# Attention's value product with the probabilities as the stationary operand, and heads turned back by transposes

### Which function is being tuned?

```python
def _attend(q, k, v):              # per block of queries
    s = jnp.einsum('bqhd,bkhd->bhqk', qblk, k).astype(jnp.float32) * ATTN_SCALE
    p = jax.nn.softmax(s, axis=-1).astype(v.dtype)
    return jnp.einsum('bhqk,bkhd->bqhd', p, v)

def _layer(x, mod, p, ctx_ckv=None, ctx_kr=None, rope=None):
    h = _rms(x, p['g_attn_pre']) * (1.0 + scale_a) + shift_a
    proj = h @ p['w_in']                    # q_lora 256, kv_lora 128, k_rope 32, sgu u 512, v 512
    ...
    attn = _attend(q, k, val)               # 8 heads, keys 96 wide, values 64 wide
    sgu = _sgu(u, v, ...)
    mix = jnp.concatenate([attn, sgu], axis=-1) @ p['w_o']
    x = x + gate_a * _rms(mix, p['g_attn_post'])
    h = _rms(x, p['g_ffn_pre']) * (1.0 + scale_f) + shift_f
    f = jnp.square(jax.nn.relu(h @ p['w_ff1'])) @ p['w_ff2']      # hidden 4096
    return x + gate_f * _rms(f, p['g_ffn_post'])
```

### What was edited?

The probabilities become the stationary operand, 128 queries at a time, and one head's 64 value columns with a single column of ones stream through: 8 products of 65 columns per step where S had 2 of 512 and P0 and P1 4 of 256. Tokens now lie on partitions with their sums beside them; VectorE takes the reciprocal of 4 columns and multiplies 4 x 64 elements per head into a tile attn. Each pair of heads is turned back to catT by four transposes and a copy on ScalarE: three pairs inside the attention, the fourth among the next group's projections, for P1 in the MLP behind its second ff1. The output projection and some MLP weight transfers wait on the turns. Vt has the layout 8 x 66.

```diff
-    Vt = put("S", 0, "Vt", [128, 10, 4, 192], BF16)
+    Vt = put("S", 0, "Vt", [128, 10, 8, 66], BF16)
-    rec = [put("T", 6 + 2 * i, "rec%d" % i, [128, 512], F32) for i in range(2)]
+    attn = put("T", 6, "attn", [128, 4, 512], BF16)
+    inv = [small("inv%d" % i, [128, 4], F32) for i in range(2)]
...
-              "P0": [[], [], q_[0:2] + [("K", (0, 0))], ...
+              "P0": [[], [], q_[0:2] + [("t", 3), ("K", (0, 0))], ...
...
-             "P0": ["oo", "offf", "offf", "sffs", "sfffs", "off", "oo", "oo"],
-             "P1": ["o", "o", "os", "os", "os", "ops", "opp", "oopp"]}
+             "P0": ["oo", "offf", "offf", "tsffs", "sfffs", "toff", "oo", "too"],
+             "P1": ["o", "o", "os", "tos", "os", "tops", "opp", "toopp"]}
...
+        def turn(g, p):                                        # TensorE
+            b = bank_of("t", g, p)
+            claim(b, ("t", g, p))
+            for h in (2 * p, 2 * p + 1):
+                pe.wait_ge(*acc_bank(g, h).out_dve.at(("acc", g, h)))
+            for t in range(4):
+                mm = pe.transpose(b.ap.bitcast(BF16)[:, t * 128:(t + 1) * 128], attn[:, t, p * 128:(p + 1) * 128], ident_bf[:, :])
+            mm.then_inc(b.full.mark(("t", g, p)))
...
-                        pe.wait_ge(*acc_bank(g, 7).out_dve.at(("acc", g, 7)))
+                        pe.wait_ge(*bank_of("t", g, 3).out_act.at(("t", g, 3)))
...
                 if g == "S":
                     for j in range(2):
-                        kt = 2 * i + j
-                        mm = pe.matmul(b.ap, Vt[:, kt, h // 2, lo:lo + 128], PT[n % 3][:, j * 512:(j + 1) * 512], start=kt == 0, stop=kt == 9)
+                        for t in range(4):
+                            mm = pe.matmul(b.ap[:, 66 * t:66 * t + 65], PT[n % 3][:, j * 512 + t * 128:j * 512 + (t + 1) * 128], Vt[:, 2 * i + j, h, 0:65], start=i + j + t == 0,
+                                           stop=i + j == 5, skip_group_check=True)
                 else:
-                    for j in range(4):
-                        s = j // 2
-                        mm = pe.matmul(b.ap[:, s * 256:(s + 1) * 256], Vt[:, j, h // 2, lo:lo + 128], PT[n % 3][:, j * 256:(j + 1) * 256], start=j % 2 == 0, stop=j % 2 == 1)
+                    for t in range(4):
+                        for j in range(2):
+                            lo = (t // 2 * 2 + j) * 256 + t % 2 * 128
+                            mm = pe.matmul(b.ap[:, 66 * t:66 * t + 65], PT[n % 3][:, lo:lo + 128], Vt[:, t // 2 * 2 + j, h, 0:65], start=j == 0, stop=j == 1, skip_group_check=True)
...
+        def turn(g, p):                                        # ScalarE
+            b = bank_of("t", g, p)
+            act.wait_ge(*b.full.at(("t", g, p)))
+            act.activation(out=catT[CAT[g]][:, p, :], in_=b.ap.bitcast(BF16)[:, 0:512], func=AF.Copy).then_inc(b.out_act.mark(("t", g, p)))
...
-            def reciprocal(h):
-                o = (h % 2) * 64
-                b = acc_bank(g, h)
-                act.wait_ge(*b.full.at(("acc", g, h)))
-                act.activation(out=rec[h % 2][o:o + 64, :], in_=b.ap[64 - o:128 - o, :], func=AF.Ln).then_inc(rec_act.mark((g, h, "ln")))
-                act.wait_ge(*rec_act.at((g, h, "ln")))
-                act.activation(out=rec[h % 2][o:o + 64, :], in_=rec[h % 2][o:o + 64, :], func=AF.Exp, scale=-1.0).then_inc(rec_act.mark((g, h)))
...
             def normalise(h):                                  # VectorE
-                o = (h % 2) * 64
                 b = acc_bank(g, h)
-                dve.wait_ge(*rec_act.at((g, h)))
-                dve.tensor_tensor(out=catT[CAT[g]][o:o + 64, h // 2, :], in0=b.ap[o:o + 64, :], in1=rec[h % 2][o:o + 64, :], op=ALU.mult).then_inc(b.out_dve.mark(("acc", g, h)))
+                sums = b.ap[:, 0:264].rearrange("p (t d) -> p t d", d=66)
+                dve.wait_ge(*b.full.at(("acc", g, h)))
+                if h >= 2:
+                    dve.wait_ge(*acc_bank(g, h - 2).out_dve.at(("acc", g, h - 2)))
+                dve.reciprocal(out=inv[h % 2][:, :].unsqueeze(2), in_=sums[:, :, 64:65]).then_inc(inv_dve.mark((g, h)))
+                dve.wait_ge(*inv_dve.at((g, h)))
+                dve.tensor_tensor(out=attn[:, :, h * 64:(h + 1) * 64], in0=sums[:, :, 0:64], in1=inv[h % 2][:, :].unsqueeze(2).to_broadcast([128, 4, 64]), op=ALU.mult).then_inc(
+                    b.out_dve.mark(("acc", g, h)))
...
         pool.wait_ge(*acc_bank("P1", 7).out_dve.at(("acc", "P1", 7)))
         w2_dma(3)
+        pool.wait_ge(*bank_of("t", "P1", 3).full.at(("t", "P1", 3)))
         w1_dma(4)
```

More of the change, by code:

```diff
@@ L153, in build_program @@
     bnv = small("bnv", [128, 4, 6], F32)
-    assert const_at[0] <= REGION["GF"], const_at[0] - REGION["CONST"]
     rows = put("GF", 0, "rows", [98, 128], F32)
@@ L222, in build_program @@
     gv = put("U", 0, "gv", [128, 4, 512], F32)
-    Vt = put("S", 0, "Vt", [128, 10, 4, 192], BF16)
+    Vt = put("S", 0, "Vt", [128, 10, 8, 66], BF16)
     PT = [put("T", 2 * i, "PT%d" % i, [128, 1024], BF16) for i in range(3)]
-    rec = [put("T", 6 + 2 * i, "rec%d" % i, [128, 512], F32) for i in range(2)]
+    attn = put("T", 6, "attn", [128, 4, 512], BF16)
+    inv = [small("inv%d" % i, [128, 4], F32) for i in range(2)]
     otmp = [put("U", 4 * i, "otmp%d" % i, [128, D], F32) for i in range(2)]
     junk = put("W", 0, "junk", [128, 1024], BF16)
+    assert const_at[0] <= REGION["GF"], const_at[0] - REGION["CONST"]
     X1_AT = [("S", 6), ("S", 10), ("V", 0), ("V", 4)] + [("B", 4 * t) for t in range(4)]
@@ L271, in build_program @@
     stats_act = sig("stats_act")
-    rec_act = sig("rec_act")
+    inv_dve = sig("inv_dve")
     prep_dve = sig("prep_dve")
@@ L303, in build_program @@
                     V_[8:10] + [("K", (0, 512)), ("K", (0, 1024))]],
-              "P0": [[], [], q_[0:2] + [("K", (0, 0))], q_[2:4] + V_[0:1], q_[4:6] + [("K", (1, 0))], q_[6:8] + V_[1:2], [("K", (2, 0))] + V_[2:3], [("K", (3, 0))] + V_[3:4]]}
+              "P0": [[], [], q_[0:2] + [("t", 3), ("K", (0, 0))], q_[2:4] + V_[0:1], q_[4:6] + [("K", (1, 0))], q_[6:8] + V_[1:2], [("K", (2, 0))] + V_[2:3], [("K", (3, 0))] + V_[3:4]]}
     BESIDE["P1"] = BESIDE["P0"]
@@ L349, in run @@
             pass
-    WEAVE = {"S": ["m", "k", "m", "k", "k", "m", "", "m", "s", "s", "m", "ks", "m", "ks", "f", "m", "kf", "m", "f", "f", "m", "kf", "m", "kf", "f", "m", "kf", "m", "f", "f",
-                   "m", "f", "m", "f", "", "m", "", "m", "f", ""],
-             "P0": ["oo", "offf", "offf", "sffs", "sfffs", "off", "oo", "oo"],
-             "P1": ["o", "o", "os", "os", "os", "ops", "opp", "oopp"]}
+    WEAVE = {"S": ["m", "k", "m", "k", "k", "m", "", "m", "s", "s", "m", "ks", "tm", "ks", "f", "m", "kf", "m", "f", "f", "m", "kf",
+                   "tm", "kf", "f", "m", "kf", "m", "f", "f", "m", "f", "tm", "f", "", "m", "", "m", "f", ""],
+             "P0": ["oo", "offf", "offf", "tsffs", "sfffs", "toff", "oo", "too"],
+             "P1": ["o", "o", "os", "tos", "os", "tops", "opp", "toopp"]}
     def weave(g, n, parts):
@@ L369, in side_banks @@
             contents[g]["s"] = [[("sgu", g, k)] for k in range(4)]
+            contents[g]["t"] = [[("t", g, p)] for p in range(3)]
             n = 0
@@ L387, in bank_of @@
             return F[i[1]]
+        if kind == "t" and i[0] == 3:
+            return F[0] if g == "P1" else beside({"S": "P0", "P0": "P1"}[g], "t", 3)
         if kind == "h2":
             return F[i[0] % 2]
-        return Q[7] if g == "P0" or kind == "sgu" else Q[4 + i[0] % 4]
+        return Q[7] if g == "P0" or kind in ("sgu", "t") else Q[4 + i[0] % 4]
     def acc_bank(g, h):
@@ L567, in projections @@
                         pe.matmul(q.ap, ckvT(g)[:, k * 128:(k + 1) * 128], w_uvl_bf[:, :], start=True, stop=True).then_inc(q.full.mark(("V", g, k)))
+                    if kind == "t":
+                        turn(full_before(g), 3)
                     if kind == "K":
@@ L601, in out_proj, with turns @@
             yield
+        def turns(g):
+            for p in range(3):
+                turn(g, p)
+                yield
         def attention(g):
             steps = steps_of(g)
-            parts = {"S": {"m": mods(), "k": late_keys(g), "s": sgu(g), "f": front("P0")}, "P0": {"o": out_proj("S"), "s": sgu(g), "f": front("P1")},
-                     "P1": {"o": out_proj("P0"), "s": sgu(g), "p": prep_first()}}[g]
+            parts = {"S": {"t": turns(g), "m": mods(), "k": late_keys(g), "s": sgu(g), "f": front("P0")}, "P0": {"t": turns(g), "o": out_proj("S"), "s": sgu(g), "f": front("P1")},
+                     "P1": {"t": turns(g), "o": out_proj("P0"), "s": sgu(g), "p": prep_first()}}[g]
             def scores(n):
@@ L641, in values @@
                     claim(b, ("acc", g, h))
-                lo = (h % 2) * 64
                 pe.wait_ge(*S[n % 2].out_act.at(("s", g, n)))
@@ L720, in pe_program @@
                 ff1(sg, fc)
+                if sg == 0 and fc == 1:
+                    turn("P1", 3)
```

(11 more changed lines are left out.)

### Where does the old version spend its time?

How to read it: one execution, slowest core, us unless ns; L and a number is a source line. 1 busy time by engine, 2 the same in 40 slices (tenths; PEclk the granted TensorE clock), 3 DMA queues, 4 the chain that set the end, 5 groups by cost and what they waited for, 6 DMA issues and landing times.

```text
span 712.5 us, 12117 instructions; the slowest of 8 cores (703.1 to 712.5 us)
## 1 busy us (share of the span) xinstructions
PE 581.7 (82%) x3847; PEld 354.0 (50%) x3913; DVE 325.4 (46%) x681; ACT 322.2 (45%) x669; POOL 41.4 (6%) x84
## 2 busy tenths in 40 slices
PE   0034696886988796976899999999999999999994
PEld 0024342333444452433456666666667666666662
DVE  4823668442467657756453253234225225325223
ACT  4116265577567835578435234333324414423222
POOL 8022000010010000010101000000000000000000
PEclk9999798899999989999899999999999999999998
DMA  7999950389538034181999900001001001001001
GB/s 189 158 216 162 231 90 0 64 132 228 109 55 201 0 60 79 60 178 20 165 164 173 184 32 36 1 2 60 2 1 60 2 1 60 1 1 60 1 1 59
DMA packets 15275, 58.78 MB, mean 82 GB/s; under 512 B 3196, under 2 KB 4976, under 8 KB 11248
## 3 DMA queue, kind: packets, MB, share of 16 engines
q0 software_dynamic: 9504, 48.32, 35.5%
q1 hardware_dynamic: 5712, 9.70, 4.6%
HBM read 86.80 MB, written 6.95 MB: 132 GB/s over the span
## 4 chain that ended last, share of the span: by engine, by line
PE 61%; DMA 15%; DVE 8%; issue 7%; ACT 7%; POOL 1%; DVEq 0%; ACTq 0%; POOLq 0%
PE ps L708 21%; PE ps L694 20%; DMA wmA<-w_mod 6%; DMA wmB<-w_mod 5%; DMA w<-w_ff 4%; PE ps L598 4%; PE ps L483 3%; PE ps L533 2%; PE ps L436 2%; PE ps L539 1%; PE ps L551 1%; PE ps L469 1%; ACT PT L936 1%; PE ps L647 1%; PE ps L630 1%
## 5 line engine op out<-in xcount | busy, mean ns | idle before, releaser
L694 PE MATMUL ps<-h2T,w 128*128 128x256 bf16 x1536 | 196.3, 273 | 3.2 <-ACT rl L961 1.4
L708 PE MATMUL ps<-w,hid 128*128 128x512 bf16 x727 | 185.6, 379 | 2.2
L694 PEld LDWEIGHTS ps<-h2T,w 128*128 128x128 bf16 x1536 | 149.5, 98 | 58.6 <-issue 5.8
L1403 DVE TENSOR_TENSOR hid<-rl 128x256 bf16<-128x256 f32 x192 | 80.7, 423 | 182.1 <-ACT rl L961 175.2
L961 ACT ACTIVATE rl<-ps 128x256 f32<-128x256 f32 x192 | 73.5, 384 | 189.4 <-PE ps L694 181.2
L708 PEld LDWEIGHTS ps<-w,hid 128*128 128x128 bf16 x768 | 73.4, 98 | 56.2
L936 ACT ACTIVATE PT<-ps 128x1024 bf16<-128x1024 f32 x56 | 56.6, 1020 | 11.1 <-PE ps L630 10.6
L598 PE MATMUL ps<-w_o_bf,catT 128*128 128x512 bf16 x182 | 47.6, 406 | 1.2 <-DVE h2T L1364 0.6
L426 PE MATMUL ps<-sT,wmA 128*128 128x2 bf16 x128 | 4.4, 165 | 40.1 <-DMA wmA<-w_mod 26.9
L598 PEld LDWEIGHTS ps<-w_o_bf,catT 128*128 128x128 bf16 x192 | 19.8, 104 | 21.9 <-issue 5.8
L1376 DVE TENSOR_TENSOR catT<-ps,rec 64x512 bf16<-64x512 f32 x24 | 16.5, 687 | 28.4 <-ACT rec L932 28.3
(11 more groups left out here) (255 smaller groups left out, 676.4 us busy)
## 6 DMA issues: line engine op xcount, KB each, us to landing
w<-w_ff POOLq DMA_DIRECT2D x16, 1024.0 KB, 15.8
wmB<-w_mod POOLq DMA_DIRECT2D x8, 1024.0 KB, 14.4
wmA<-w_mod POOLq DMA_DIRECT2D x4, 1024.0 KB, 29.7
xfP<-xp POOLq DMA_DIRECT2D x8, 512.0 KB, 26.1
xfO<-xs POOLq DMA_DIRECT2D x4, 512.0 KB, 9.3
xfS<-xs POOLq DMA_DIRECT2D x4, 512.0 KB, 45.0
w_o_bf<-w_o POOLq DMA_DIRECT2D x1, 2048.0 KB, 17.5
x<-xs POOLq DMA_DIRECT2D x4, 512.0 KB, 17.6
```

What stands on the lines that cost most here:

```text
L694: mm = pe.matmul(b.ap[:, 0:256], w1[fc // 4][:, kc, (fc % 4) * 128:(fc % 4 + 1) * 128], h2T[sg % 2][:, kc, :], start=kc == 0, stop=kc == 7)
L708: mm = pe.matmul(b.ap, hid[r][:, i * 128:(i + 1) * 128], w2[fc // 4][:, fc % 4, half * 512:(half + 1) * 512], start=fc == 0, stop=fc == 31)
L1403: dve.tensor_tensor(out=hid[n % NH][:, :], in0=rl[fc % 2][:, :], in1=rl[fc % 2][:, :], op=ALU.mult).then_inc(hid_dve.mark((sg, fc)))
```

### What were the times without the change?

| stretch of core 0, us | what | PE busy | DVE busy | ACT busy | granted clock | DMA share |
|---|---|---|---|---|---|---|
| 124 to 166 | attention S | 33.26 | 17.93 | 29.55 | 0.94 | 0.66 |
| 166 to 210 | attention S | 37.63 | 20.43 | 27.23 | 0.92 | 0.56 |
| 236 to 284 | attention P0 | 36.06 | 31.59 | 27.53 | 0.89 | 0.27 |
| 305 to 348 | attention P1 | 32.32 | 23.68 | 30.89 | 0.88 | 0.62 |
| 348 to 400 | MLP, first tokens | 51.63 | 21.50 | 22.21 | 1.00 | 1.02 |
| 450 to 700 | MLP | 247.20 | 82.54 | 83.63 | 1.00 | 0.05 |

### What was expected?

No engine was taken as full in the attention stages; part of each is a chain from score to normalisation. Gains of 5 us in the first stage and 4 in each prompt stage, less 3, gave 10 us: 711 us, between 703 and 719.

### Did it help?

Run time went down by 1.0%.

The change took 713.08 us (median of 4 runs, 712.56 to 714.97), the kernel before beside it 720.49 us: ratio 0.9898, 95% interval 0.9856 to 0.994. The profiled execution of the change took 713.21 us, its slowest core a span of 712.1 us. Times of many executions here are medians of all of them, while the ratios and their intervals leave out those in which cores of the chip ran at a lower granted clock.

A forecast was written before the change was run, and what follows sets the result against it.

The forecast's parts named there:

- The side and the range: Whole kernel: faster by over 1% at 0.62, within 1% 0.31, slower by over 1% 0.07; between 703 and 719 us.
- the sum: Whole kernel: first attention stage 5 us, prompt stages 4 us each, less 3 us added, 10 us gained.
- The chain in the prompt stages: Prompt attention: ScalarE's logarithm and exponential lie on the path before the normalisation; removing them gains 4 us per stage.
- The gain in the latents' attention: First attention stage, 124 to 210 us: 5 us less, with mod-weight transfers hiding half of TensorE's saving there.
- TensorE's saving: Value products in the attention stages: 0.15 us less in each of 56 steps, 8 us of work.
- The cost of the value products: Attention steps: eight products of 65 columns take about 0.45 us with the tail, where two of 512 take 0.59.
- the way to 733 us: Value products: stationary changes do not hide, 448 products cost 134 ns each; TensorE 60 us, not 34. Slower by over 1%: 0.07.
- The turns: 12 turns beside other work, each four transposes (0.39 us) and a ScalarE copy (about 0.6 us); 3 us with later weight release.
- the later release of the MLP weights: MLP weights are released later, behind the last turn; counted within the 3 us added.

### Why was the prediction right, and which of its terms were not?

**The main cause.** The kernel is faster because ScalarE's logarithm and exponential for the softmax's reciprocal are gone from the two prompt stages, where they stood in ScalarE's row in front of a head's normalisation and of the next exponential. The change took 712.38 us where the kernel before took 717.78 (ratio 0.9931); with the reciprocal left out of the kernel before (VectorE multiplies by ones instead) it took 712.54 us (0.9935); with two ScalarE copies of that size put back into the change 717.99 us (1.0011). The two attention stages of the prompts went from 44.4 to 41.3 and from 38.6 to 37.3 us, to 41.2 and 35.6 us without the reciprocal, and to 45.9 and 39.0 us with the pair put back. Whether the pair's time on ScalarE or its place in the chain counts more was not tried apart.

**Forecast and measurement.** Forecast were 711 us, 10 us less, from 5 us in the latents' attention, 4 in each prompt stage, less 3 for the turns. Measured were 713.08 against 720.49 us in the first timing (ratio 0.9898, 0.9856 to 0.994) and 5 us less in the second. The side and the range held; the sum was too large, about twice what many runs show. That 711 lies so near to 713 us is in part luck: the stages give about 4 us (3.1, 1.3 and 0.9 less, 1.0 more in the MLP), and some 3 us of the first timing's 7.4 are not in them.

- *The chain in the prompt stages: right in kind, too large in size, and half of it read off the wrong wait.* The two stages were put at 4 us each, with TensorE's 9.0 us of waits for the accumulator bank as the sign that the reciprocal lies on the path; they gave 3.1 and 1.3 us. One wait of 4.9 us, more than half of the 9.0, is not the reciprocal's: it lies in the first prompt stage, where the normalisation stands in VectorE's row behind the normalisation of the next group's projections, and it is 4.8 us with only the reciprocal left out and 5.2 us with the change. As the mean of eight cores the bank waits fell from 5.9 to 5.7 us in the first prompt stage and from 3.0 us to none in the second. So the 3.1 us of the first came mostly otherwise. As far as the traces show it, the pair no longer held up other work: on one core an exponential that stood behind the pair on ScalarE started 1.0 us after its scores before and 0.1 us in the change, and TensorE's waits for other work of VectorE fell by 1.7 us. In the second prompt stage leaving out only the reciprocal gave 3.0 us, the change 1.3. The change also has the turns there (transposes and copies that bring pairs of heads back), and the granted clock in this stage was 0.85 with the change and 0.90 without the reciprocal and the turns; which of the two takes the difference was not tried alone.
- *The gain in the latents' attention: the step that failed.* It was put at 5 us, with the modulation-weight transfers hiding half of TensorE's saving. They hid nearly the whole gain: the stage went from 83.2 to 82.3 us. Counted from its first exponential the change is 3.1 us ahead at step 16 and level at step 27 of 40 (57.3 us in both). TensorE came sooner to products whose weights were still on the way, and waited 7.0 instead of 4.2 us for them (mean of eight cores). With the last six of these transfers cut to a quarter of their bytes this stage took 72.3 us with the change and 81.0 us in the kernel before: the saving is there, 8.7 us, once the transfers are out of the way. How it divides between the reciprocal and the products was not tried.
- *A second cost, which the prediction did not have: the clock.* On one core, after a wait of 5.86 us for the weights a pair of score products took 1.04 us instead of 0.60, at a granted clock of 0.50, the lower of the two levels of 2.4 and 1.2 GHz. The Trainium skill, "TensorE: Matmul & The Clock Gate", section "HAM oscillation — how this bites in real kernels", describes how waits for DMA between bursts of products drop TensorE to half its clock; the trace of this core agrees, with the 1.04 and 0.60 us. Over the eight cores the mean granted clock in the latents' attention fell from 0.94 to 0.87 of full speed, and came back to 0.95 with the small transfers. The waits for weights are not its only cause: with two ScalarE copies put back into the change one core waited 0.0 us for weights in this stage, and its clock was still at 0.50 for 17 us (0.80 over the stage), right behind 7 us in which TensorE was busy for 6.0. What else lowers it was not isolated.
- *The cost of the value products: right.* Eight of 65 columns, each with its own stationary operand, took 0.40 us at full clock (0.45 forecast) where two of 512 took 0.59; the loads of the stationary operand hide, and the way to 733 us, with 134 ns for each product, did not open. (The 26 us more of TensorE that stood behind those 733 would give 747 if all of them showed; the forecast does not say that it counts about half.) With 128 columns streamed eight took 0.61 us and the kernel 716.24 us (ratio 0.9982): of 11 us more work some 3.7 show. So the forecast was right to count only part of TensorE's saving. What it gives on its own is not shown: the old products without the reciprocal and without turns were as fast (712.54 us) as the new ones with turns (712.38 us). The Trainium skill, "TensorE: Matmul & The Clock Gate", section "Back-to-back issue gap", gives about 81 ns per product for a stream of loads and products of 128 columns; here eight took 0.61 us with their tail, at most 76 ns each, and the measurement decides.
- *The turns: parts as forecast, their cost on the path not isolated.* The transposes and copies that turn the heads back were put at 3 us with the later release of the MLP weights. ScalarE's twelve copies took 597 ns each (0.6 forecast), and TensorE's 48 transposes 5.3 us. The MLP's first group of tokens took 1.0 us more (72.5 to 73.5). It is not shown that the turn or the later release does that: without the reciprocal and without any turn it took 74.2 us, so a stage that is reached sooner gives some of its lead back there. That the MLP's weights are still landing is a likely reason, not isolated.

### What carries over to other kernels?

Before a saving is counted in a stage, see what TensorE meets there in program order: here a product whose weights were on the way held up the attention steps behind it for 5.86 us, and work made faster only arrived sooner at that wait. Cutting the transfer to a quarter, in both versions, told at once how large the hidden saving is (8.7 us here). And to value a change with several parts, take the one part out of the old kernel and put it back into the new one: two runs showed that the visible gain comes and goes with the reciprocal's pair on ScalarE (712.54 us without it in the old kernel, 717.99 us with it back in the new one). A wait that names a chain's last link is not yet the chain's: of the 9.0 us for the accumulator bank the longest, 4.9 us, was still 4.8 us when the reciprocal was gone.

### What was not expected of the hardware?

A wait can cost more than its length: 5.86 us of waiting for weights was followed by 5.6 us at half the granted clock, with 1.04 us for a pair of scores that takes 0.60 otherwise. The change, with less TensorE work in the latents' attention (5.6 us less busy on one core), had the lower granted clock there, 0.88 against 0.94; and with two ScalarE copies put back a core that waited for no weights was at half clock for 17 us. And the load phase, the same in both kernels, took between 83.1 and 91.2 us on single cores of two executions, more than the whole effect.
